# Contiguous first tiles, memory projection inside the first projection, LayerNorm in five parts, memory items over conv units

## The chip, the cores and the metric

One Trainium2 chip, all 8 cores, each running the same program on its own part of the sequence. The time is the device time of the slowest core, in microseconds (us); 2988.75 is the median of three runs (2986.3 to 2991.79). PE is the matmul engine, ACT the scalar (activation) engine, DVE the vector engine, POOL the GpSimd engine; SP issues DMAs. Each engine takes its own instructions in order, and semaphores tie them together.

## What is computed

Four layers of a streaming encoder. Core c holds 1536 frames of a prompt (1024 of its own and 512 of left context, of which 128 are dropped in each layer) and 16 frames of a sample. Cut to what matters:

```python
h = rms_norm(x, norm_g)
z = h @ w_in                          # 2048 -> 4864 columns
a_val, a_glu, a_gate, bq, bk, bv, b_gate, cq, c_gate = split(z)
mk, mv = split(rms_norm(mem, mem_norm_g) @ w_mem_kv)    # 256 memory tokens
u = a_val * sigmoid(a_glu)
c = causal_dwconv(concat(left, u))    # width 31
c = silu(layer_norm(c)) @ w_pw + b_pw
y_a = c * silu(a_gate)
y_b = windowed_attention(bq, bk, bv, sinks, bias) * silu(b_gate)
y_c = softmax(cq @ mk.T) @ mv * silu(c_gate)
x = x + concat(y_a, y_b, y_c) @ w_out
```

## The kernel before, in words

Activations lie transposed, channels on partitions. `hT` holds the normalised input (16 chunks of 128 channels by 1552 frames, bf16). Each layer treats its frames in three tiles ("thirds", `main_tiles`) of 512, 448 and 464 frames in layer 0, shrinking by 128 in all per layer. Weights come as blocks of 2048 columns per partition into a ring of six slots (`ring`); POOL issues each load when the last use of the block six places earlier is over, so a block's place in the order decides when it is asked for.

The order of work is one list, `plan(l)`, which all engines walk; each picks the steps that concern it, in the same order. A step is a tuple: `("in", m, i)` is one unit of the first projection (16 matmuls, block m, third i; m 14 to 21 are q, 22 to 29 the attention gates, 0 to 7 the conv inputs, 8 to 11 the conv gates, 30 to 33 memory queries, 34 to 37 memory gates), `key` and `vtok` are keys and token-major values, `mk` and `mv` memory keys (four blocks) and values (four blocks, two PSUM banks), `msq` and `mem` the memory's square sums and its normalisation for a layer (through `memnT` and two load buffers `mst`), `qk`, `nrm`, `tp`, `pv` an item of windowed attention, `mqk`, `mnrm`, `mtp`, `mpv` an item of memory attention (scores, normalised probabilities, transposes and their copy, value matmuls), `conv` one conv unit (31 matmuls with diagonal matrices that `dg` builds on DVE), `lna` and `lnb` LayerNorm of a third, `pw` the pointwise projection, `out` one unit of the output projection, `rstd` the inverse root mean square of the next layer's input. `bank_table` gives units of projection, memory and output three PSUM banks in rotation (0, 1, 2), attention scores and the LayerNorm sums banks 3 and 4, transposes 5 and 6, the pointwise groups 5, 6 and 7.

In layer 0 the input tiles are loaded by SP (L743), squared on ACT (L1147), summed on PE (L879), and scaled on DVE (L1393). DVE's first instruction waits for the sinks and the final scale (L777, L778), loaded behind the first three tiles. Layer 0 computes its memory keys and values after the last gate unit, the other layers at their start. The results go through two f32 staging buffers `kvs` (ACT L1173, L1180), which SP stores (L800, L803) before they can be used again; `kvs` lies in region `rd`, where the bias tables of windowed attention are loaded next (L811, L812).

At the end of a layer the output units run m = 0 to 11 over the three thirds, then m = 12 to 15 for the first third, the second, the third. DVE adds each unit's PSUM result to x (L1576), ACT squares it, POOL adds up the squares (L723). `rstd` then sums over channels on PE (L1123), ACT takes Ln and Exp (L1369, L1371), and DVE multiplies a third of `hT` in one instruction over all 16 chunks (L1589).

In the conv stage unit u has: scores of memory item u, value matmuls of item u - 1, conv unit, softmax of item u, transposes of item u. The PE waits at L1058 for ACT's copy of the transposes (L1274).

LayerNorm of a third: `lna` casts the conv output to bf16 (DVE L1536), squares it (ACT L1309), and sums both over channels on PE (L1085, L1090); `lnb` forms the variance (DVE L1544, L1547), subtracts the mean (L1550), takes Ln and Exp (ACT L1316, L1318), multiplies (DVE L1553), then for four chunks tanh and scale on ACT (L1324, L1325) and the product on DVE (L1557). Tanh, and Ln with Exp, need different ACT tables; each switch is a table load. Gate units need tanh (ACT L1241) and a product (DVE L1440) before their bank is free. The order was:

```python
st += [("lnb", 0)] + g[0][:2] + [("lna", 1)] + g[0][2:] + [("pw", 0), ("lnb", 1)]
st += g[1][:2] + [("lna", 2)] + g[1][2:] + [("pw", 1), ("lnb", 2)] + g[2] + [("pw", 2)]
```

Of the kernel before, what the change touches and what calls it, by code (L numbers as in the profile page):

```python
# [6 lines left out]
F32 = mybir.dt.float32  # L7
# [18 lines left out]
def prepare(x_prompt, x_sample, mem_prompt, cache_swa_k, cache_swa_v, cache_conv, cache_mem_k,  # L26
# [88 lines left out]
    for c in range(8):  # L115
# [6 lines left out]
        xT = np.ascontiguousarray(xw.T.reshape(KC, 128, TWS).transpose(1, 0, 2))  # L122
        maskr = np.zeros((1, 2 * 192), np.float32)
        if q == 0:
# [10 lines left out]
            xT=xT, maskr=maskr, memT=memT, ckT=ckT, cv=cv, ccT=ccT, cmkT=cmkT, cmv=cmv, w_in_r=w_in_r,  # L135
# [98 lines left out]
def unit(m, i):  # L234
    return ("in", m, i)
# [6 lines left out]
def plan(l):  # L242

    st = []
    if l == 0:
# [4 lines left out]
        rest = [unit(m, i) for m in list(range(18, 22)) + list(range(22, 30)) for i in range(3)]  # L250
        for q in range(4):
            rest.insert(3 + 4 * q, ("msq", q))
        for q in range(4):
            rest.insert(22 + 4 * q, ("mem", q, 0))
# [28 lines left out]
    for u in range(12):  # L283
# [20 lines left out]
    for k, (m, i) in enumerate(out_units()):  # L304
        st.append(("out", m, i))
        if l + 1 < L:
            if (m, i) == (13, 1):
                st.append(("rstd", 0))
            if (m, i) == (13, 2):
                st.append(("rstd", 1))  # L310
            if k in (24, 28, 32, 36):
                st.append(("mem", (k - 24) // 4, l + 1))
# [105 lines left out]
def th_table():  # L418

    no, end = {}, []  # L420
    for s in PLAN:
# [7 lines left out]
        elif kind == "lnb":  # L429
# [1171 lines left out]
```

## Time and profile before

| | us |
|---|---|
| median of three runs | 2988.75 |
| profiled execution | 2990.39 |
| its span on the slowest core (core 1) | 2988.5 |
| shortest and longest span of the eight cores | 2976.1, 2988.5 |
| PE busy | 2580.5 (86%) |
| ACT busy | 1225.5 (41%) |
| DVE busy | 1156.2 (39%) |
| POOL busy | 331.3 (11%) |

Mean granted clocks of the cores lie between 0.953 and 0.957. Busy shares in 40 equal slices of the span, in tenths (9 is 90% or more), from the page:

```profile
PE   2589699986998999998699799999789799998695
...
PEclk9799899998999999999899999999989999999797
DMA  6254522200687632220079843231069853330264
```

Each slice is 75 us. The PE row has its dips at the start, in slice 5 (end of layer 0's first projection) and near the end of each layer; DMA is fullest in the output stage of each layer. A digit only says that something is there; the stage table, the waits and the timeline say what.

### The profile page before, as it was taken

To read this page: it belongs to the slowest core of one execution; us is meant where nothing else is said; L and a number is where in the kernel's file an instruction comes from. 1 tells how busy PE (TensorE), PEld (TensorE's weight loads), DVE (VectorE), ACT (ScalarE), POOL (GpSimd) and SP (SyncE) were. 2 spreads that over 40 slices of the span, in tenths; PEclk is the share of its full clock that TensorE was granted. 3 is DMA by queue.
4 is the path that set the end of the run, shared out by engine and by line. 5 is a ranking of instruction groups with operands and counts; after the bars stand their busy time and mean duration, and the time that the engine had idled before them with its cause. 6 is when DMAs were issued, how large, how long until landed. Compare 5 with 4: busy or idle time off the path is not lost.

```text
span 2988.5 us, 51438 instructions; the slowest of 8 cores (2976.1 to 2988.5 us)
## 1 busy us (share of the span) xinstructions
PE 2580.5 (86%) x17208; PEld 1468.5 (49%) x17208; DVE 1156.2 (39%) x3422; ACT 1225.5 (41%) x3105; POOL 331.3 (11%) x454
## 2 busy tenths in 40 slices
PE   2589699986998999998699799999789799998695
PEld 1344355443444555555345455555445566556363
DVE  2222266644324015655332403565333303564324
ACT  1222267534432125764443223674443223653521
POOL 0000000000243000000024200000023200000042
PEclk9799899998999999999899999999989999999797
DMA  6254522200687632220079843231069853330264
GB/s 136 77 104 82 104 36 45 36 1 20 120 223 163 111 57 49 40 46 6 18 141 228 162 81 57 43 52 22 17 119 224 159 93 63 52 51 1 41 141 147
DMA packets 134894, 251.88 MB, mean 84 GB/s; under 512 B 23280, under 2 KB 91056, under 8 KB 134640
## 3 DMA queue, kind: packets, MB, share of 16 engines
q0 software_dynamic: 38768, 134.53, 28.4%
q1 hardware_dynamic: 75136, 82.21, 9.7%
q10 hardware_dynamic: 20736, 31.86, 2.9%
q8 instruction: 147, 2.41, 0.3%
q14 instruction: 107, 0.88, 0.1%
HBM read 337.53 MB, written 46.10 MB: 128 GB/s over the span
## 4 chain that ended last, share of the span: by engine, by line
PE 72%; DVE 7%; DMA 7%; ACT 7%; issue 5%; SPq 1%; POOL 0%; ACTq 0%; DVEq 0%; POOLq 0%
PE ps L949 36%; PE ps L1114 14%; PE ps L1071 8%; DMA ru<-xscr 2%; DMA ring<-w_in_r 2%; DMA xscr<-ru 2%; PE ps L969 2%; PE ps L936 2%; PE ps L990 2%; PE ps L992 1%; PE ps L923 1%; DVE rd L1464 1%; ACT rp L1274 1%; DVE hT L1393 1%; PE ps L1020 1%
## 5 line engine op out<-in xcount | busy, mean ns | idle before, releaser
L949 PE MATMUL ps<-hT,ring 128*128 128x448 bf16 (+8 forms) x6912 | 1263.0, 342 | 33.3 <-DVE gy L1440 28.0
L949 PEld LDWEIGHTS ps<-hT,ring 128*128 128x128 bf16 x6912 | 668.2, 99 | 576.6 <-issue 79.6
L1114 PE MATMUL ps<-gy,ring 128*128 128x448 bf16 (+6 forms) x3072 | 540.7, 339 | 14.4 <-DVE ru L1576 14.4
L1114 PEld LDWEIGHTS ps<-gy,ring 128*128 128x128 bf16 x3072 | 301.6, 98 | 253.2 <-issue 23.8
L1440 DVE SCALAR_TENSOR_TENSOR gy<-th,ps 128x448 bf16<-128x448 f32 (+6 forms) x192 | 111.4, 581 | 687.4 <-ACT th L1241 687.1
L1261 ACT ACTIVATE rp<-rd,nm 128x193 bf16<-128x193 f32 x608 | 270.2, 449 | 103.1 <-DVE nm L1464 102.9
L1071 PE MATMUL ps<-ru,rd 128*128 128x384 bf16 (+3 forms) x1488 | 264.4, 335 | 0.0
L1464 DVE CUSTOM_DVE_ANT_0 rd<-ps,rd,nsink 128x192 f32<-128x192 f32 x608 | 216.9, 413 | 112.5 <-PE ps L969 90.5
L696 POOL DMA_DIRECT2D ring<-w_in_r x152 | 80.8, 533 | 1421.5 <-PE ps L949 1079.1
L1241 ACT ACTIVATE th<-ps 128x448 f32<-128x448 f32 (+6 forms) x192 | 98.0, 511 | 338.6 <-PE ps L949 332.5
L723 POOL TENSOR_TENSOR rq<-rq,rp 128x384 f32<-128x384 f32 (+6 forms) x180 | 188.8, 1051 | 336.3 <-ACT rp L1353 273.8
L1346 ACT ACTIVATE hT<-ru,par 128x448 bf16<-128x448 f32 (+4 forms) x144 | 94.1, 653 | 296.4 <-DVE ru L1576 296.4
L1071 PEld LDWEIGHTS ps<-ru,rd 128*128 128x128 bf16 x1488 | 143.1, 97 | 106.5 <-issue 2.0
L1576 DVE TENSOR_TENSOR ru<-ps,ru 128x448 f32<-128x448 f32 (+4 forms) x144 | 86.3, 606 | 273.2 <-PE ps L1114 194.8
L1224 ACT ACTIVATE rq<-ps 128x384 bf16<-128x384 f32 (+3 forms) x96 | 48.8, 509 | 227.1 <-PE ps L949 227.1
L1477 DVE TENSOR_SCALAR rp<-rp,rden 128x192 bf16<-128x192 bf16 x616 | 124.5, 265 | 16.7
L696 POOL DMA_DIRECT2D ring<-w_out_r x64 | 35.2, 550 | 797.1 <-PE ps L949 769.8
L1280 ACT ACTIVATE rp<-ps 128x512 bf16<-128x512 bf16 x152 | 90.8, 597 | 72.2 <-PE ps L992 69.0
L1302 ACT ACTIVATE rq<-ps,par 128x448 f32<-128x448 f32 (+6 forms) x48 | 29.0, 603 | 214.1 <-PE ps L1071 127.0
L1261 ACT ACTIVATION_READ_ACCUMULATOR rp<-rd,nm 128x1 f32 x608 | 113.5, 187 | 0.0
L1085 PE MATMUL ps<-rd,onesdiv 128*128 128x448 bf16 (+6 forms) x48 | 16.4, 488 | 88.7 <-DVE rd L1536 88.7
L1494 DVE TENSOR_REDUCE nm<-ps 128x2 f32<-128x512 f32 (+1 forms) x84 | 53.9, 683 | 99.7 <-PE ps L1036 99.7
(163 smaller groups left out, 2376.8 us busy)
## 6 DMA issues: line engine op xcount, KB each, us to landing
ring<-w_in_r POOLq DMA_DIRECT2D x152, 512.0 KB, 6.1
ring<-w_out_r POOLq DMA_DIRECT2D x64, 512.0 KB, 7.4
xscr<-ru ACTq DMA_DIRECT2D x48, 224.0 KB, 6.8
ru<-xscr SPq DMA_DIRECT2D x48, 192.0 KB, 6.1
ring<-w_mk_r POOLq DMA_DIRECT2D x16, 512.0 KB, 6.8
ring<-w_mv_r POOLq DMA_DIRECT2D x16, 512.0 KB, 11.0
ru<-xscr SPq DMA_DIRECT2D x32, 224.0 KB, 7.8
ru<-xscr SPq DMA_DIRECT2D x32, 200.0 KB, 7.0
```

Source lines behind the costliest of these rows:

```text
L696: e.dma_start(out=ring[s][:, :], in_=src[l, m]).then_inc(w_land[s], 16)
L723: e.tensor_tensor(out=acc(l)[:, a0:a0 + n], in0=acc(l)[:, a0:a0 + n], in1=sqt[r % 2][:, 0:n], op=ALU.add).then_inc(sq_add, 1)
L949: mm = e.matmul(ps[:, 0:n], lhsT=w[:, kc * 128:(kc + 1) * 128], rhs=hT[:, kc, t0:t0 + n], start=(kc == 0), stop=(kc == KC - 1))
L1071: mm = e.matmul(ps[:, 0:np_], lhsT=dgs[c % 2][:, k, :], rhs=uT[:, c, t0 - 30 + k:t0 - 30 + k + np_], start=(k == 0), stop=(k == 30))
L1114: mm = e.matmul(ps[:, 0:n], lhsT=w[:, kc * 128:(kc + 1) * 128], rhs=gy[:, kc, t0 - 128:t0 - 128 + n], start=(x == 0), stop=(x == KC - 1))
L1241: e.activation(out=x[:, 0:n], in_=ps[:, 0:n], func=AF.Tanh, scale=0.5).then_inc(th_set, 1)
L1261: mm = e.activation(out=pb[no % 3][:, x, 0:193], in_=sx[s[2] % 2][:, x, 0:193], func=AF.Exp, scale=-1.0, bias=nm[no % 2][:, x:x + 1], accu ...
L1280: e.activation(out=x[:, 0:512], in_=ps[:, 0:512], func=AF.Copy)
L1346: e.activation(out=hT[:, m, t0:t0 + n], in_=x[:, 0:n], func=AF.Copy, scale=par[(l + 1) % 2][:, m:m + 1])
L1440: e.scalar_tensor_tensor(out=gy[:, gate_slot(m), t0 - 128:t0 - 128 + n], in0=x[:, 0:n], scalar=1.0, in1=ps[:, 0:n], op0=ALU.add, op1=ALU.m ...
L1464: mm = e.tensor_tensor_reduce(out=x[:, kv * 2 + p, 0:192], in0=ps[:, p * 256:p * 256 + 192], in1=bias[:, y, :], scale=-1.0, scalar=nsink[: ...
L1477: mm = e.tensor_scalar(out=p, in0=p, scalar1=rden[no % 2][:, x:x + 1], scalar2=0.5, op0=ALU.mult, op1=ALU.mult)
```

## The change

1. The input tiles of layer 0 come from a second, host-made copy `xN` in which each tile is contiguous: 8 KB per partition in one piece.
2. `mk`, `mv` and the memory's normalisation `mem` of every layer move into the projection units m 18 to 29, one block between two units. `kvs` moves to region `rp` (over the probabilities); the first softmax of a layer now waits for its stores. The bias load moves to the step of unit (14, 2). `memnT` and `mst` have one place for all layers.
3. The scaling of a third of `hT` becomes four steps `scale` of four chunks each; those of the first two thirds lie between the last output units, the others beside the first units of the next layer, whose order becomes key, value, the four q units of the first third, then the rest.
4. LayerNorm becomes `lnc` (cast and squares), `lna` (sums), `lnb` (variance, centring, Ln, Exp), `lnm` (multiplication) and `lnd` (tanh and product), placed separately.
5. Transposes and value matmuls of memory item u - 1 stand ahead of and behind conv unit u.

The core of the diff:

```diff
@@ plan
-        st += rest + [("mk", h) for h in range(4)] + [("mv",)]
-    else:
-        st += [("mk", 0), ("mk", 1), ("rstd", 2), ("mk", 2), ("mk", 3), ("mv",)]
-        st += [("key", 0), ("vtok", 0), ("key", 1), ("key", 2)] + [("vtok", g) for g in range(1, len(value_groups(l)))]
-        st += [unit(m, i) for m in list(range(14, 22)) + list(range(22, 30)) for i in range(3)]
+    else:
+        st += [("key", 0), ("scale", 1, 3), ("vtok", 0), ("rstd", 2)] + [unit(14, 0), ("scale", 2, 0), unit(15, 0), ("scale", 2, 1)]
+        st += [unit(16, 0), ("scale", 2, 2), unit(17, 0), ("scale", 2, 3), ("key", 1), ("key", 2)]
+        st += [("vtok", g) for g in range(1, len(value_groups(l)))] + [unit(m, i) for i in (1, 2) for m in (14, 15, 16, 17)]
+    rest = [unit(m, i) for m in list(range(18, 22)) + list(range(22, 30)) for i in range(3)]
+    k = 3
+    if l == 0:
         for q in range(4):
-            rest.insert(3 + 4 * q, ("msq", q))
...
+            rest.insert(k, ("msq", q))
+            k += 3
+    for q in range(4):
+        rest.insert(k, ("mem", q, l))
+        k += 3
+    for x in [("mk", h) for h in range(4)] + [("mv",)]:
+        rest.insert(k + 1, x)
+        k += 2
+    st += rest
...
         if 1 <= u <= nb:
-            st.append(("mpv", u - 1))
+            st.append(("mtp", u - 1))
         if u == 11:
-            st.append(("lna", 0))
+            st += [("lna", 0), ("lnb", 0), ("lnc", 1)]
         st.append(("conv", c, i))
         if u < nb:
             st.append(("mnrm", u))
         if i == 0 and c < 3:
             st.append(("dg", c + 1))
-        if u < nb:
-            st.append(("mtp", u))
+        if 1 <= u <= nb:
+            st.append(("mpv", u - 1))
+        if u == 9:
+            st.append(("lnc", 0))
+    st += [("lnm", 0), ("lna", 1)]
     if nb == 12:
-        st.append(("mpv", 11))
+        st.append(("mtp", 11))
+    st += [("lnd", 0), ("lnb", 1)]
     g = [[unit(8 + c, i) for c in range(4)] for i in range(3)]
-    st += [("lnb", 0)] + g[0][:2] + [("lna", 1)] + g[0][2:] + [("pw", 0), ("lnb", 1)]
-    st += g[1][:2] + [("lna", 2)] + g[1][2:] + [("pw", 1), ("lnb", 2)] + g[2] + [("pw", 2)]
+    st += g[0][:1] + ([("mpv", 11)] if nb == 12 else []) + g[0][1:] + [("pw", 0), ("lnc", 2), ("lnm", 1)]
+    st += g[1][:2] + [("lna", 2), ("lnd", 1), ("lnb", 2)] + g[1][2:] + [("pw", 1), ("lnm", 2)]
+    st += g[2][:2] + [("lnd", 2)] + g[2][2:] + [("pw", 2)]
...
+        parts = {(12, 1): [("rstd", 0)], (13, 1): [("scale", 0, 0)], (14, 1): [("scale", 0, 1)], (15, 1): [("scale", 0, 2)],
+                 (12, 2): [("scale", 0, 3), ("rstd", 1)], (13, 2): [("scale", 1, 0)], (14, 2): [("scale", 1, 1)], (15, 2): [("scale", 1, 2)]}
@@ sync
-                    e.dma_start(out=xn[k % 3], in_=xT_d[:, :, j * 128:(j + 1) * 128]).then_inc(xn_land[k % 3], 16)
+                    e.dma_start(out=xn[k % 3].rearrange("p a b -> p (a b)"), in_=xN_d[j]).then_inc(xn_land[k % 3], 16)
@@ vector, scale
+                    mm = e.tensor_tensor(out=hT[:, 4 * x:4 * x + 4, t0:t0 + n], in0=hT[:, 4 * x:4 * x + 4, t0:t0 + n],
+                                         in1=rst[:, a0:a0 + n].unsqueeze(1).to_broadcast([128, 4, n]), op=ALU.mult)
```

## Rows read from the trace of the kernel before

**Rows 1.** Stages, core 1, last core 6: us; busy PE, PEld, DVE, ACT, POOL; clock; DMA share; GB/s.

```profile
315.00:358.00 43.00, 16.53 (x106) 9.98 (x104) 4.38 (x18) 4.22 (x12) 4.76 (x9) 0.74 0.88 156
...
945.00:996.00 51.00, 38.61 (x338) 25.43 (x335) 15.51 (x11) 9.02 (x19) 8.27 (x13) 0.93 0.91 167
996.00:1136.00 140.00, 140.00 (x769) 75.06 (x768) 13.93 (x23) 27.71 (x60) 8.45 (x16) 1.00 0.38 63
...
1444.00:1524.00 80.00, 51.64 (x259) 26.11 (x256) 33.70 (x45) 43.86 (x64) 2.11 (x4) 0.83 0.19 37
...
996.00:1136.00 140.00, 140.00 (x771) 74.88 (x770) 13.99 (x24) 27.32 (x58) 8.20 (x16) 1.00 0.38 62
```

**Rows 2.** PE's waits, whole span: waiter, releaser, total us, times, longest.

```profile
PE ps L1085 <- DVE rd L1536: 88.7, 10, 11.9
...
PE ps L1058 <- ACT rp L1274: 42.0, 42, 1.3
PE ps L949 <- DVE gy L1440: 28.0, 4, 7.2
PE ps L969 <- DVE nm L1464: 23.7, 1, 23.7
...
PE ps L907 <- DMA ring<-w_mv_r: 18.6, 12, 2.4
PE ps L1114 <- DVE ru L1576: 14.4, 5, 4.2
...
PE ps L898 <- DVE ru L1576: 8.3, 3, 3.0
...
PE ps L1123 <- POOL rq L723: 7.0, 5, 2.3
...
PE ps L923 <- DMA ring<-w_in_r: 5.2, 3, 1.9
...
PE ps L907 <- ACT rd L1173: 2.8, 1, 2.8
```

**Rows 3.** Start: timeline (start, us), then DMA queues from 10 to 20 us.

```profile
5.23 24.31 SPq L743 DMA_DIRECT2D rp<-xT  x1
...
39.62 4.29 DVE L1393 SCALAR_TENSOR_TENSOR hT<-rd,par,rp 128x128 bf16<-128x128 f32 x16 [0.32 <-DVE nsink L1380]
...
q0 software_dynamic: 413, 1.48, 88.7%
q1 hardware_dynamic: 421, 0.21, 11.6%
```

**Rows 4.** Timeline of layer 1's LayerNorm stage.

```profile
1433.55 1.09 DVE L1536 CAST rd<-rq 128x1792 bf16<-128x1792 f32 x1
...
1447.49 2.02 DVE L1553 TENSOR_TENSOR rq<-rq,rk 128x1792 f32<-128x1792 f32 x1 [6.86 <-ACT rk L1318]
...
1456.37 0.63 DVE L1557 SCALAR_TENSOR_TENSOR rd<-th,rq 128x448 bf16<-128x448 f32 x1 [0.68 <-ACT rq L1325]
...
1462.54 6.22 PE L949 MATMUL ps<-hT,ring 128*128 128x448 bf16 x32
...
1473.21 0.62 DVE L1544 TENSOR_TENSOR rk<-rd 128x448 f32<-128x448 f32 x1
...
1476.60 0.58 ACT L1318 ACTIVATE rk<-rk 128x448 f32<-128x448 f32 x1
...
1479.51 1.28 ACT L1324 ACT_TABLE_LOAD   x1 [2.33 <-DVE rq L1553]
```

**Rows 5.** DMA issues: tile, engine, count, KB each, median us to landing.

```profile
ring<-w_in_r POOLq DMA_DIRECT2D x152, 512.0 KB, 6.1
...
omk<-rd SPq DMA_DIRECT2D x16, 128.0 KB, 9.2
```

**Rows 6.** DVE: the diagonals by form; one scaling of `hT` in the timeline.

```profile
L1524 DVE TENSOR_TENSOR rd<-identb,par 128x3968 bf16<-128x3968 bf16 x16 | 68.5, 4284 | 0.0
...
923.55 8.69 DVE L1589 TENSOR_TENSOR hT<-hT,rd 128x8192 bf16<-128x8192 bf16 x1 [4.08 <-ACT rd L1371]
```

More of the change, by code:

```diff
@@ L428, in th_table @@
             end.append(("in", l, s[2], s[3]))
-        elif kind == "lnb":
+        elif kind == "lnd":
             for c in range(4):
@@ L470 @@
     "p": place([("p%d" % i, [128, 4, 256], BF16) for i in range(3)] + [("pt%d" % i, [128, 1024], BF16) for i in range(2)], RP),
+    "kvs": place([("kvs%d" % i, [128, 512], F32) for i in range(2)], RP),
     "sqt": place([("sqt%d" % i, [128, 512], F32) for i in range(2)], RP),
@@ L562, in build_body @@
     rst = carve(rd, "kv", "rst")
[L563 removed]
+    kvs = [carve(rp, "kvs", "kvs%d" % i) for i in range(2)]
     kT = carve(rk, "k", "kT"); vtok = carve(rk, "k", "vtok")
@@ L631, in build_body @@
     for s in PLAN:
-        for k in [s] if s[1] == "in" and kind_of(s[2]) == "gate" else [s + (c,) for c in range(4)] if s[1] == "lnb" else []:
+        for k in [s] if s[1] == "in" and kind_of(s[2]) == "gate" else [s + (c,) for c in range(4)] if s[1] == "lnd" else []:
             th_count[k] = len(th_count) + 1
@@ L787, in _ @@
                         t = mst_order[mst_no[s] + 1]
-                        if not (t[1] == "mem" and t[2] == 0 and t[3] > 0):
+                        if t[0] == l:
                             load_mem(t)
@@ L803, in _ @@
                         e.dma_start(out=omv_o[l][:, mt, :], in_=kvs[mt][:, :]).then_inc(kv_st[mt], 16)
+                elif kind == "key" and s[2] == len(key_tiles(l)) - 1:
+                    wait_freed(e, ("key", l, s[2]))
+                    e.dma_start(out=okp_o[l], in_=k32[:, 0:128]).then_inc(key_st, 16)
+                    e.dma_start(out=oks_o[l][:, 112:128], in_=k32[:, 128:144]).then_inc(key_st, 16)
+                    if l > 0:
+                        load_mem((l, "mem", 0, l))
+                elif kind == "in" and s[2] == 14 and s[3] == 2:
+                    wait_freed(e, ("vtok", l, len(value_groups(l)) - 1))
+                    e.dma_start(out=ovp_o[l], in_=v32).then_inc(key_st, 16)
+                    e.dma_start(out=ovs_o[l][112:128, :], in_=vs32[:]).then_inc(key_st, 16)
                     if l == 0:
@@ L1318, in _ @@
                     e.activation(out=var[:, 0:n], in_=var[:, 0:n], func=AF.Exp, scale=-0.5).then_inc(lnr_set, 1)
+                elif kind == "lnd":
+                    i = s[2]
+                    t0, n = main_tiles(l)[i]
                     e.wait_ge(hpar_set, l + 1)
@@ L1550, in _ @@
                     e.tensor_tensor(out=z, in0=z, in1=mn.unsqueeze(1).to_broadcast([128, 4, n]), op=ALU.subtract).then_inc(cen_set, 1)
+                elif kind == "lnm":
+                    i = s[2]
+                    q = 3 * l + i
+                    t0, n = main_tiles(l)[i]
+                    z = cvo[:, :, t0 - 128:t0 - 128 + n]
                     e.wait_ge(lnr_set, q + 1)
@@ L1581, in _ @@
                         e.tensor_tensor(out=xfin(m)[:, t0 - 512:t0 - 512 + np_], in0=ps[:, 0:np_], in1=x[:, 0:np_], op=ALU.add).then_inc(freed(key), 1)
-                elif kind == "rstd":
-                    i = s[2]
-                    p = l - 1 if i == 2 else l
+                elif kind == "scale":
+                    i, x = s[2], s[3]
+                    p = l - 1 if i == 2 or (i == 1 and x == 3) else l
                     t0, n = main_tiles(p)[i]
```

83 lines of the change are left out of this document (32 added, 51 removed).

## The prediction

> **What bounds the kernel now.** I read the table of stages first, then the list of who waited for whom on the PE, then the timeline at the places with the longest waits. The table [rows 1] shows two kinds of stage. From 996 to 1136 us the PE is busy for all of its 140 us at a granted clock of 1.00: nothing can be gained there except by doing less. From 315 to 358, 945 to 996 and 1444 to 1524 it is busy for 16.5 of 43, 38.6 of 51 and 51.6 of 80 us, at clocks of 0.74, 0.93 and 0.83. So the PE sets the time, and what can be won is its waits (about 408 us: the span less 2580.5 us busy) and what it loses at the lower clock after them. The work that the change moves is the same before and after; the whole question is which waits vanish and which new ones come. The waits by cause are in [rows 2]. Five of them, 18.6 + 14.4 + 8.3 + 7.0 + 5.2 = 53.5 us, lie at the three changes of layer; 88.7 and 28.0 lie in the LayerNorm stages; 42.0 between conv units; 23.7 and 2.8 at the end of the first projection of layer 0.
>
> **Part 1, first x tiles.** A tile is 1 MB. Before, it is written in pieces of 512 bytes, and SP, which issues the loads, is stuck 24.31 us on the third one; only then do the sinks and the final scale go out, and the vector engine writes the first normalised tile at 39.62, right behind the instruction that waits for them [rows 3]. From 10 to 20 us the DMA engines are 88.7 + 11.6% busy, and the 421 pieces of SP's queue alternate about one to one with the 413 of the weight queue, which are eight times as large [rows 3]. With pieces of up to 8 KB each turn of SP's queue carries 16 times as much, so the three tiles should be in by about 23 us. The sinks follow in pieces of 40 bytes, one turn each, against the remaining weights: I put their landing at 30 us, an estimate between 24 (they take no turns worth counting) and 34 (the engines, nearly full in these rows, finish their total at almost the same time). Everything behind keeps its pace, since later tiles do not wait for their loads. **Gain 9 us, between 5 and 15.**
> The Trainium skill ("DMA: Bandwidth & Descriptors", Specifications) asks for at least 512 bytes per transfer for full rate, and by that rule these pieces are already long enough and the gain would be zero. The same page (Queues, rings and completion order) says that an engine takes turns between queues; the 421 to 413 pieces of [rows 3] agree with the turns, and they are why I keep 9.
>
> **Part 2, end of layer 0's projection.** Before, four stores out of two staging buffers (9.2 us each to land [rows 5]) run one after the other, then the bias tables load into the region behind them, then the first softmax can begin: 23.7 us of wait, and 2.8 us for the staging buffer [rows 2]. After, the bias loads during the first units, because its region no longer holds the staging buffers, and the stores lie some 12 units (about 40 us) ahead of the first attention item, whose softmax now waits for them. Both waits go, and with them about 3 us of low clock (0.74 in [rows 1]). New: the fourth block of value weights takes the slot of the gate block whose last unit is directly ahead of the value matmuls. The three blocks before it last 3 x 1.7 = 5.1 us; a landing takes 6.1 [rows 5] and its issue about 0.5, so the PE waits about 1.5. **Gain 28 us.** If key and value blocks waited as they do now at the layer starts (18.6 us in three layers, 6 each), it would be 22.
>
> **Part 3, changes of layer.** Before, each normalisation of a third of h is one instruction of 7 to 9 us (8.69 in [rows 6]); the vector engine can't empty the output units' PSUM banks meanwhile, and key and value weights, for which only two ring slots are free, land late under the output stage's stores. After, it is four instructions of about 2.2 us, each behind an output unit's addition of 0.6, inside the 3 us of one unit. The third normalisation runs beside the four q units (12 us) in four parts of 2 us; the key unit that needs it comes after them. The key and value weights are asked for in mid-projection, with DMA share 0.38 instead of 0.91 [rows 1]. All 53.5 us go; of the clock (0.93 in one such window) I count 8 us for three layers. New: the row sum of each of the first two thirds is read one unit (3 us) after the last addition of that third, where the chain of addition, square and GpSimd addition takes about 3.5: 0.5 us six times; in layers 1 to 3 one value block lands within 0.5 us of its use. **Gain 53.5 + 8 - 4.5 = 57 us.** The memory loads and scaling that leave the output stage hide beside 60 us of projection; if they didn't, the key unit would wait by one load, some 8 us a layer.
>
> **Part 4, memory items.** The 42.0 us of [rows 2] are 42 waits of 1.0 us for the copy of the transposed probabilities, between transposes and value matmuls. After, a conv unit of 4.2 to 6.7 us stands between them, and the copy (1.0 us) ends about 4.3 us after the item's first matmul (its maximum and four exponentials lie ahead of it), inside it. But the vector engine's building of the conv diagonals (4.28 us, three per layer in conv [rows 6]) now ends behind the next item's turn when units are short: the item's maximum, exponentials and then the copy slip by about 2 us. In layers 0 and 1 (conv units of 5.8 us and more) that is covered; I count 0.5 us three times in layer 2 and 1.3 three times in layer 3. **Gain 39 us** net, 42 less 5, plus 2 from waits of the same kind on the probabilities.
>
> **Part 5, LayerNorm.** I followed layer 1, in the new order, with the durations of [rows 4], counting from the end T of the last conv unit. The cast of the second third (1.09) waits for that unit, because it overwrites its diagonals: T + 1.2; its mean and square matmuls run at T + 1.4 to 2.9 (wait 1.0). Then three gate units of 3.0 each (6.22 for two with their tail), to T + 11.9; the fourth needs the bank of the first. That one is emptied late: the first third is multiplied by T + 3.5 (2.02); from there to its last product is 7.5 us (from 1447.49 + 2.02 to 1456.37 + 0.63 in [rows 4]); from the next third's first vector instruction to the end of its Exp 4.0 (1473.21 to 1476.60 + 0.58); then a table load 1.28, tanh 0.54 and the gate's product 0.62: T + 17.7. **The PE waits 5.8.** The second third's tail behaves alike, but there the wait falls on the fourth pointwise matmul group, whose bank waits behind the same table switch: 5.0 us. The last third costs 0.9, waiting for its own products. So 12.7 us of wait a layer take the place of (88.7 + 28.0 + 3 for the first third) / 4 = 30: about 69 us in all. The clock: layer 1's stage has 51.6 us of busy time where its columns need 46.0 at 2.4 GHz (each 448-column matmul starts 0.187 us after the last); two restarts instead of four give back about 4 us a layer. **Gain 69 + 16 = 85 us, between 45 and 105:** the lower end if a wait of the present size (88.7 / 10 = 8.9 us in [rows 2]) stays once per layer, the upper if the table switches overlap more than I let them.
>
> **The sum.** 9 + 28 + 57 + 39 + 85 = 218 us. The profiled execution took 2990.4 us (span 2988.5), so it becomes 2772; the median of the runs shown, 2988.75, is 1.6 less: **2771 us**.
>
> **The rivals.**
> A: *the LayerNorm stages stay bound by ScalarE and VectorE.* The gate units' tanh stands in ScalarE's queue behind eight activations and a table switch; if the handoffs are longer than I count, the wait moves from the mean matmul to the PSUM banks and stays half as large. For it: the chain is 16 us long and only three units stand beside it. Price 43 us: 2814.
> B: *the weights of memory keys and values stall in their new place.* Six ring slots serve one-unit blocks there. Price 6 us in each of four layers, as now, and a little clock: 2796.
> C: *the first tiles come no earlier*, as the engines are already full between 10 and 30 us: 2780.
> D, **slower**: *the pauses are what pays for the full clock.* With 190 us of pauses gone from all eight cores, the granted clock of the dense stretches could fall. The new busy time is about 2555 us; it would have to stretch by 224 us, that is the clock would have to fall below 0.92 of what it is now, before the change loses. Against it: 140 us of unbroken matmuls run at 1.00 on core 1 and on core 6 alike in [rows 1], and the other six cores have the same row.
> The Trainium skill ("TensorE: Matmul & The Clock Gate", Part 1) tells of a limiter that takes a die to 13/16 of the clock once three cores run dense matmuls; by that the dense work of 2555 us would take 3145, and the kernel 3360. By [rows 1] it doesn't act on this kernel.
>
> **How the numbers follow.** The parts as computed: 0.71. A: 0.14. B: 0.07. C alone: 0.05. D: 0.02. Something smaller in between: 0.01. The forecast's own spread, from the bounds of parts 1 and 5, is 2740 to 2806; reaching to A with 20 us for small new waits gives **2738 to 2835**. About 0.2% (6 us) is what a measurement of this kernel can tell from no change. All cases but D are far beyond it: faster 0.97, same 0.01, slower 0.02.
>
> **What would show it.** The first normalised tile before 31 us (part 1). No wait before the first attention item of layer 0 (part 2). No normalisation of h over 2.3 us, no wait for value weights over 2 us (part 3). The 42 waits for the copied probabilities gone, a few of about 1 us left in layers 2 and 3, each behind a building of diagonals (part 4). In each LayerNorm stage one wait of 5 to 6 us ahead of the fourth gate unit and one of about 5 inside the second pointwise group, none over 2 us at the mean matmuls; stages of 62 to 68 us in layers 0 and 1 where they were 90 and 80 (part 5). The forecast fails if PE's waits come to more than 250 us where I expect about 216, or if the rows of dense stretches show a clock below 1.00.

## The result and the profile after

The changed kernel takes 0.9434 [0.9416, 0.9453] of the time before. Its profiled execution took 2817.3 us (span 2815.7 on core 2, 2802.6 on the shortest), beside 2990.4 before: 173 us less, where 218 were forecast. The median of its four executions, 2863.18 us (2817.27 to 3150.13), contains disturbed ones, in which the cores of one die show mean clocks down to 0.83 while the other die keeps 0.97; the ratio leaves them out, and undisturbed it takes about 2820. The forecast of 2771 was 49 us too low by this, and 45 by the profiled execution (2817.3 against 2772). It lies inside its range.

From the page (busy time by engine; busy tenths in 40 slices, now of 70 us):

```profile
PE 2556.4 (91%) x17157; PEld 1469.0 (52%) x17208; DVE 1153.9 (41%) x3449; ACT 1227.3 (44%) x3105; POOL 339.4 (12%) x454
...
PE   2579899998999999999899999999899999999895
...
```

Busy time is 2556 us (forecast: 2555). The deep dips at the ends of the layers are gone; what is left between the start and the last slice are single 8s. So the time that the PE works came out about as worked out, and most of what is missing lies in its waits: 2815.7 - 2556.4 = 259 us instead of 216. (This profile holds 17157 of the 17208 matmuls; a_same, the same kernel with all of them recorded, has 2561.3 us busy of 2812.9, so 252 us of waits.) Both are over the 250 us that the prediction had named as the sign of its failing. The PE's waits over the whole span (waiter, releaser, total us, times, longest):

```profile
PE ps L878 <- ACT rd L1146: 48.9, 12, 20.5
PE ps L948 <- DVE gy L1447: 21.8, 4, 5.7
PE ps L989 <- DVE rp L1484: 19.0, 38, 0.9
PE ps L1100 <- ACT rp L1342: 16.4, 4, 4.2
PE ps L906 <- DMA ring<-w_mv_r: 15.2, 4, 4.7
...
PE ps L1057 <- ACT rp L1275: 9.9, 6, 2.6
PE ps L887 <- ACT gy L1159: 9.3, 4, 4.0
PE ps L1122 <- POOL rq L725: 5.8, 6, 1.3
...
PE ps L935 <- DVE hT L1605: 5.4, 2, 2.8
...
PE ps L948 <- DMA ring<-w_in_r: 5.1, 3, 4.0
PE ps L1084 <- DVE rd L1543: 5.0, 4, 1.4
...
PE ps L968 <- DVE nm L1471: 2.8, 1, 2.8
```

The mean matmuls' 88.7 us [rows 2] have shrunk to 5.0 (L1084) and the 23.7 us ahead of layer 0's attention to 2.8 (L968); the copied probabilities have fallen from 42 waits to 6, the output units' banks (14.4 + 8.3) to none. New are the rows of L1100 (pointwise groups) and `hT` L1605 (scaling by parts), and the value weights still cost 15.2 us, four times at nearly 4 instead of twelve times at 1.5.

Where the time was won, stretch by stretch, from the first matmuls of each stage in the timelines of both kernels (us):

| stretch | before | after | gained | forecast |
|---|---|---|---|---|
| start to the first key unit | 54.4 | 49.2 | 5.2 | 9 |
| layer 0's projection, to its first conv unit | 528.7 | 514.8 | 13.9 | 28 |
| output and next projection, three times | 1547.9 | 1515.5 | 32.4 | 57 |
| conv and LayerNorm stages, four times | 705.9 | 586.8 | 119.1 | 39 + 85 |
| layer 3's output | 151.7 | 149.5 | 2.2 | - |
| sum (span) | 2988.5 | 2815.7 | 172.8 | 218 |

Two rows hold 39 of the missing 45 us of span. For the three changes of layer, busy and idle can be taken apart, from the busy time of the PE in each stretch (us; idle is the stretch less busy):

| from the first output unit of | stretch | busy | idle | stretch after | busy | idle |
|---|---|---|---|---|---|---|
| layer 0 | 558.59 | 538.81 | 19.8 | 543.65 | 533.20 | 10.4 |
| layer 1 | 514.30 | 490.29 | 24.0 | 507.56 | 490.88 | 16.7 |
| layer 2 | 474.99 | 444.34 | 30.6 | 464.31 | 442.65 | 21.7 |

Busy time fell by 5.6, -0.6 and 1.7 = 6.7 us (forecast 8 for the clock). Idle time fell from 74.4 to 48.8, by 25.6 where 49 were forecast. The 53.5 us of old waits did go, but 26.9 us of new ones came, where 4.5 had been counted: 10.6 for value weights, 5.1 for the next unit's weights, 5.4 for the scaling, 5.8 for the square sums.

### The profile page after: what moved, and what is told of

It is laid out like the page before. It is cut to its first block, busy times and chain, and to the rows that moved or that the text cites. A ratio compares the mean times of both kernels' runs of the same rounds, so it can differ in the third digit from the quotient of the medians.

```text
span 2815.7 us, 51464 instructions; the slowest of 8 cores (2802.6 to 2815.7 us)
## 1 busy us (share of the span) xinstructions
PE 2556.4 (91%) x17157; PEld 1469.0 (52%) x17208; DVE 1153.9 (41%) x3449; ACT 1227.3 (44%) x3105; POOL 339.4 (12%) x454
## 4 chain that ended last, share of the span: by engine, by line
PE 79%; DVE 7%; issue 5%; ACT 4%; DMA 4%; POOL 0%; SPq 0%; DVEq 0%; ACTq 0%; POOLq 0%
PE ps L948 36%; PE ps L1113 18%; PE ps L1070 8%; PE ps L935 2%; PE ps L968 2%; PE ps L989 2%; PE ps L991 2%; DVE rd L1471 1%; DVE hT L1400 1%; PE ps L922 1%; DMA ring<-w_mv_r 1%; PE ps L1019 1%; ACT th L1331 1%; DMA fpar<-fparams 1%; PE ps L1100 1%
## 5 line engine op out<-in xcount | busy, mean ns | idle before, releaser
L948 PE MATMUL ps<-hT,ring 128*128 128x448 bf16 (+8 forms) x6884 | 1265.7, 342 | 35.8 <-DVE gy L1447 21.8
L1113 PE MATMUL ps<-gy,ring 128*128 128x384 bf16 (+6 forms) x3059 | 534.1, 337 | 0.7
L725 POOL TENSOR_TENSOR rq<-rq,rp 128x384 f32<-128x384 f32 (+6 forms) x180 | 196.0, 1089 | 298.5 <-ACT rp L1360 237.0
L1223 ACT ACTIVATE rq<-ps 128x384 bf16<-128x384 f32 (+3 forms) x96 | 48.8, 509 | 227.9 <-PE ps L948 227.9
L1295 ACT ACTIVATE rp<-ps,nm 128x256 bf16<-128x256 f32 (+1 forms) x168 | 77.3, 471 | 77.6 <-DVE nm L1501 77.6
L1495 DVE TENSOR_TENSOR gy<-ps,gy 128x512 bf16<-128x512 f32 (+1 forms) x80 | 53.6, 670 | 94.8 <-PE ps L1019 94.7
L1408 DVE SCALAR_TENSOR_TENSOR gy<-gy,par,memr 128x256 bf16<-128x256 f32 x64 | 26.5, 479 | 158.8 <-DMA gy<-memT 97.2
```

The source lines that it names most:

```text
L725: e.tensor_tensor(out=acc(l)[:, a0:a0 + n], in0=acc(l)[:, a0:a0 + n], in1=sqt[r % 2][:, 0:n], op=ALU.add).then_inc(sq_add, 1)
L948: mm = e.matmul(ps[:, 0:n], lhsT=w[:, kc * 128:(kc + 1) * 128], rhs=hT[:, kc, t0:t0 + n], start=(kc == 0), stop=(kc == KC - 1))
L1113: mm = e.matmul(ps[:, 0:n], lhsT=w[:, kc * 128:(kc + 1) * 128], rhs=gy[:, kc, t0 - 128:t0 - 128 + n], start=(x == 0), stop=(x == KC - 1))
```

## The experiments

Each kernel ran beside the kernel before on the same chip. The column "against the change" is the difference of its ratio from 0.9429 (the changed kernel in a_same), times 2985 us. The interval of a ratio is worth 4 to 8 us either way (21 for c_ln), so differences under some 8 us are not resolved by the ratios; where one is read, a trace has to carry it.

| run | ratio to before | against the change, us |
|---|---|---|
| a_same, the change again | 0.9429 [0.9413, 0.9446] | 0 |
| a_x, old tile loads | 0.9455 [0.9428, 0.9482] | +8 |
| a_ln, old LayerNorm order | 0.9719 [0.9704, 0.9735] | +87 |
| a_mem, old memory items | 0.9557 [0.9534, 0.958] | +38 |
| b_snk, sinks first | 0.9383 [0.936, 0.9405] | -14 |
| b_mv, memory values later | 0.9392 [0.9371, 0.9413] | -11 |
| b_dg, diagonals in halves | 0.941 [0.9389, 0.9431] | -6 |
| c_ln, variance behind the pointwise groups | 0.9334 [0.9264, 0.9404] | -28 |
| d_vb, first values and bias load later | 0.9424 [0.9406, 0.9443] | -1 |
| e_scale, scaling in one piece | 0.9481 [0.9458, 0.9504] | +15 |
| e_l0, layer 0's memory projection at its end | 0.9463 [0.9448, 0.9477] | +10 |
| b_all, five of these together | 0.9181 [0.9169, 0.9194] | -74 |

### One part undone at a time

**a_same** is the changed kernel unaltered, as the base of the differences.

> The changed kernel once more, as the yardstick of its group. From its first profile: 2817 to 2824 us, ratio to the kernel before 0.943. If that was a lucky placement of the profile, it would differ by more than 0.2%.

2814.4 us, ratio 0.9429: the result stands. Its value-weight waits came to 11.9 us, its unit-weight waits to 7.3 (15.2 and 5.1 above): the split differs, the sum hardly.

The profiles of four kernels that hold all 17208 matmuls, so that busy time and waits can be set side by side (us):

| run | span | PE busy | waits |
|---|---|---|---|
| a_same | 2812.9 | 2561.3 | 251.6 |
| a_x | 2812.8 | 2560.8 | 252.0 |
| a_ln | 2896.9 | 2571.2 | 325.7 |
| a_mem | 2853.4 | 2570.4 | 283.0 |

**a_x** takes back part 1 alone.

```diff
-                    e.dma_start(out=xn[k % 3].rearrange("p a b -> p (a b)"), in_=xN_d[j]).then_inc(xn_land[k % 3], 16)
+                    e.dma_start(out=xn[k % 3], in_=xT_d[:, :, j * 128:(j + 1) * 128]).then_inc(xn_land[k % 3], 16)
```

> The changed kernel with the old loads of the first tiles (pieces of 512 bytes), all else new. My theory: part 1 is worth only the shift of the landing of the final scale, 39.1 to 33.8 us in the two profiles, so this kernel is 5 us slower than the changed one (2823 where that has 2818), and its first normalised tile begins near 39.6 us. Rival (the shift is made up later, as the projection waits for memory tiles and weights anyway): no difference, within 1 us. Second rival (the 9 us of the prediction): 9 us slower.

8 us slower by ratio, with overlapping intervals; the spans of the two profiled executions (2812.8 and 2812.9) don't differ at all. The trace is sharper at the start. DVE's first two instructions behind its constants (start, us; in brackets the idle time and its releaser), of a_x and then of the profile after:

```profile
37.51 0.18 DVE L1387 TENSOR_SCALAR nsink<-snk 128x40 f32<-128x40 f32 x1 [35.77 <-DMA fpar<-fparams]
38.01 4.29 DVE L1400 SCALAR_TENSOR_TENSOR hT<-rd,par,rp 128x128 bf16<-128x128 f32 x16 [0.32 <-DVE nsink L1387]
```

```profile
33.92 0.18 DVE L1387 TENSOR_SCALAR nsink<-snk 128x40 f32<-128x40 f32 x1 [32.19 <-DMA fpar<-fparams]
34.42 4.29 DVE L1400 SCALAR_TENSOR_TENSOR hT<-rd,par,rp 128x128 bf16<-128x128 f32 x16 [0.32 <-DVE nsink L1387]
```

The first normalised tile comes 3.6 us earlier here and 4.8 earlier in a_same (33.18), and in both kernels it waits for the small tables, not for x: the tables land at 33.9 instead of the forecast's 30. Beside a_same the lead is 4.8 us at the first key unit (52.77 and 47.94), 3.6 at the first conv unit (561.30 and 557.71) and gone at the end. So the 5 us at the start are shown, but not that the kernel keeps them: the rival "made up later" is open.

**a_ln** takes back part 5 alone.

```diff
-            st += [("lna", 0), ("lnb", 0), ("lnc", 1)]
+            st += [("lnc", 0), ("lna", 0)]
...
+    for i in range(3):
+        st += [("lnb", i), ("lnm", i), ("lnd", i)] + g[i][:2]
+        st += [("lnc", i + 1), ("lna", i + 1)] if i < 2 else []
+        st += g[i][2:] + [("pw", i)]
```

> The changed kernel with the five LayerNorm steps put back in the old order (cast, squares and sums together, variance to product together, after the conv units). My theory, the prediction's part 5: 85 us slower, 2903 us; the waits for the cast at the mean matmuls are back (about 88 us in 10 waits), the waits inside the second pointwise group (16 us) gone. Rival (the new waits in the stage eat most of the gain, price 43): 40 us slower, 2858 us.

87 us slower: by the table of profiles above 74 us of waits and 10 of busy time. The old waits are back at their old sizes (88.7 and 28.0 in [rows 2]), here in the waits of a_ln:

```profile
PE ps L1081 <- DVE rd L1540: 91.5, 11, 11.9
...
PE ps L945 <- DVE gy L1444: 27.6, 4, 6.9
```

**a_mem** takes back part 4 alone.

```diff
-            st.append(("mtp", u - 1))
+            st.append(("mpv", u - 1))
...
-            st.append(("mpv", u - 1))
+            st.append(("mtp", u))
```

> The changed kernel with the memory items in the old order (value matmuls of item u-1 ahead of conv unit u, transposes of item u behind it). My theory, the prediction's part 4: 39 us slower less what the traces show me to have undercounted (9.9 us of waits in layers 2 and 3 instead of 5): 34 us, 2852 us, with 42 waits of 1.0 us for the copy of the transposes. Rival (the waits hide others that would come anyway, as the vector engine is late for the next item): 20 us or less.

38 us slower: 31 us of waits and 9 of busy time. The waits of a_mem have the row of 42 again:

```profile
PE ps L1057 <- ACT rp L1275: 40.9, 42, 1.1
```

**e_scale** undoes the cutting of the scaling, its first part now doing all 16 chunks.

```diff
-                    mm = e.tensor_tensor(out=hT[:, 4 * x:4 * x + 4, t0:t0 + n], in0=hT[:, 4 * x:4 * x + 4, t0:t0 + n],
...
+                    if x == 0:
+                        e.tensor_tensor(out=hT[:, :, t0:t0 + n], in0=hT[:, :, t0:t0 + n],
```

> The changed kernel with each third of hT scaled by one vector instruction again, at the place of its first part; the memory projection stays where the change put it. Theory, the scaling half of part 3: the output units' banks fill up behind an instruction of 7 to 9 us, PE waits of 3 to 5 us for the vector engine's addition come back, about twice per change of layer, and the next layer's first units wait for the last third: 25 us slower, 2840 us (ratio 0.951). Rival (the banks and the slack of the new order cover it, and part 3's gain came from the weights alone): under 8 us.

15 us slower, between the two. The long instruction and the additions that then run late, in the timeline of e_scale, and the row of its waits that grew from 5.8:

```profile
861.17 8.68 DVE L1606 TENSOR_TENSOR hT<-hT,rd 128x8192 bf16<-128x8192 bf16 x1
...
869.77 1.69 DVE L1592 TENSOR_TENSOR ru<-ps,ru 128x448 f32<-128x448 f32 x3
```

```profile
PE ps L1122 <- POOL rq L725: 16.1, 9, 4.9
```

Three additions run back to back behind the 8.68 us. The output units' banks themselves never made the PE wait; the lateness is paid at the square sums.

**e_l0** puts layer 0's memory keys and values back to the end of its projection and leaves the early bias load.

```diff
-        rest.insert(k + 1, x)
+        if l == 0:
+            rest.append(x)
+        else:
+            rest.insert(k + 1, x)
```

> The changed kernel with the memory keys and values of layer 0 behind its last gate unit again, the bias tables still loaded early; layers 1 to 3 as changed. Theory, from the change's part 2: the first softmax now waits for the stores of the staging buffers (about 15 us of PE wait where the kernel before had 23.7 with the bias load behind them), and the 3 to 5 us wait for value weights goes: 12 us slower, 2826 us (ratio 0.947). Rival (the move was worth its whole 28 us in layer 0, and what is missing lies elsewhere): 25 us slower.

10 us slower. With the projection and its stores back in their old place, three waits stand ahead of the first attention item: 6.3 and 5.6 us at its scores and probabilities and 5.2 for a staging buffer (L909), 17.1 in all where the kernel before had 23.7 + 2.8 = 26.5 [rows 2]. By difference some 9 us were the bias load behind the stores. The waits of e_l0 (the first row is 19.0 in the change):

```profile
PE ps L992 <- DVE rp L1487: 24.7, 39, 5.6
...
PE ps L971 <- DVE nm L1474: 6.3, 1, 6.3
...
PE ps L909 <- ACT rp L1175: 5.2, 1, 5.2
```

### One suspected wait taken away at a time

**b_snk** issues the sinks and the final scale ahead of the first tiles.

```diff
+            e.dma_start(out=snk[:], in_=sinks_d.rearrange("l p c -> p l c")).then_inc(const_land, 16)
+            e.dma_start(out=fpar[:], in_=fparams_d).then_inc(const_land, 16)
             load_norm(0)
```

> The changed kernel with the loads of the sinks and the final scale issued ahead of the first three tiles instead of behind them. Theory: the start is bound by the landing of those two small tables, behind all else on SP's queue (33.8 us in the profile), not by the tiles, whose first one is normalisable at 17.2 us; the first normalised tile then begins near 18 us and the kernel gains 15 us, ratio 0.938 where the changed kernel has 0.943. Rival (the tiles themselves land late once the small pieces go first, and the third is needed at 28 us): 5 to 8 us.

14 us faster. The timeline of b_snk:

```profile
5.76 0.18 DVE L1387 TENSOR_SCALAR nsink<-snk 128x40 f32<-128x40 f32 x1 [4.03 <-DMA fpar<-fparams]
...
17.08 4.29 DVE L1400 SCALAR_TENSOR_TENSOR hT<-rd,par,rp 128x128 bf16<-128x128 f32 x16 [11.13 <-ACT rp L1153]
```

The tables are there at 5.8 instead of 33.9, and the first tile is written at 17.1, bound now by its own square sums.

**b_mv** moves the memory values three units back, so that their fourth block no longer asks for the slot of the unit directly ahead.

```diff
-    for x in [("mk", h) for h in range(4)] + [("mv",)]:
+    for x in [("mk", h) for h in range(4)]:
...
+    rest.insert(k + 4, ("mv",))
```

> The changed kernel with the memory value matmuls three projection units later, the keys where they are. Theory: the 12 to 15 us of waits for value weights (one per layer, 3 to 4.7 us) come from asking for one value block two or three steps ahead of its use, while it takes 8 to 9 us to land; with three units between they vanish, and with them about 1 us of low clock each: 16 us faster, ratio 0.9375. Rival (the ring is short of slots there anyway, so the waits only move to the projection blocks behind): the waits for projection weights grow from 5 to over 12 us and the gain is 5 us or less.

11 us faster, with intervals that just touch. The value-weight row is gone, but the wait for the following units' weights has grown from 5 to 7 us to this, in the waits of b_mv:

```profile
PE ps L949 <- DMA ring<-w_in_r: 12.1, 3, 5.8
```

So the block's place in the ring was the cause of its own wait, and a part of the time is now waited for the blocks behind it. That these land late because the DMA engines are loaded there is argued; no run tried it alone.

**d_vb** moves the first value group of layers 1 to 3 behind a unit, and the bias load behind the memory tiles.

```diff
-        st += [("key", 0), ("scale", 1, 3), ("vtok", 0), ("rstd", 2)] + [unit(14, 0), ("scale", 2, 0), unit(15, 0), ("scale", 2, 1)]
+        st += [("key", 0), ("scale", 1, 3), ("rstd", 2)] + [unit(14, 0), ("vtok", 0), ("scale", 2, 0), unit(15, 0), ("scale", 2, 1)]
...
+                    if kind == "mem" and s[2] == 0:
...
+                        e.dma_start(out=bias.rearrange("p a b -> p (a b)"), in_=bias_d).then_inc(bias_land, 16)
```

> The changed kernel with the first value group of layers 1 to 3 behind unit (14, 0), and the bias tables loaded at the memory's first normalisation instead of ahead of its loads. Theory: the two waits of 2.8 us for the scaling of the second third in layers 2 and 3 vanish, and the wait of 3 to 4 us at the first square sum of the memory in layer 0 falls to 2: 7 us faster, ratio 0.9405. Rival (these are short waits whose time is lost again in later ones): no difference.

No difference. The waits aimed at did fall (hT L1605 from 5.4 to 2.6, L887 from 9.3 to 7.1), but with the value group gone from ahead of it, `rstd` reads the last third's square sums sooner and waits for them; the waits of d_vb:

```profile
PE ps L1123 <- POOL rq L725: 10.5, 9, 3.1
```

Waits of 1 to 3 us were traded for others of 1 to 3 us.

**b_dg** builds each set of diagonals in two halves (16 and 15 of the 31 taps), over two conv units.

```diff
-        if i == 0 and c < 3:
-            st.append(("dg", c + 1))
+        if i < 2 and c < 3:
+            st.append(("dg", c + 1, i))
```

> The changed kernel with each building of the diagonals split in two instructions of about 2.2 us, one behind each of two conv units. Theory: the six waits of up to 2.6 us for the copied probabilities in layers 2 and 3 (9.9 us) come from the 4.3 us instruction ahead of the next item's maximum; split, the second item still meets the second half, so at most one of about 0.5 us stays each: 7 us faster, ratio 0.9405. Rival (ScalarE's exponentials set that wait, not the diagonals): no difference.

6 us faster, with overlapping intervals. The trace settles the waits, though not the size of the gain: of six waits of 9.9 us for the copied probabilities, the waits of b_dg have one left:

```profile
PE ps L1057 <- ACT rp L1275: 0.5, 1, 0.5
```

**c_ln** moves the variance and Exp (`lnb`) of the second and last third behind the pointwise group that stood behind them, so that the product of the third before comes first on ScalarE and VectorE.

```diff
-    st += [("lnd", 0), ("lnb", 1)]
+    st += [("lnd", 0)]
...
+    st += g[0][:1] + ([("mpv", 11)] if nb == 12 else []) + g[0][1:] + [("pw", 0), ("lnc", 2), ("lnb", 1), ("lnm", 1)]
+    st += g[1][:2] + [("lna", 2), ("lnd", 1)] + g[1][2:] + [("pw", 1), ("lnb", 2), ("lnm", 2)]
```

> The changed kernel with the variance, Ln and Exp of the second third moved behind the first pointwise group, and that of the last third behind the second. Theory: the waits of 5.2 to 5.7 us at the fourth gate unit and of 4.1 inside the second pointwise group (38 us in all) come from the table switch that stands ahead of the gates' tanh on ScalarE; with it behind them both vanish, and about 4 us per layer come back ahead of the last pointwise group: 25 to 30 us faster, ratio 0.934. Rival (ScalarE and VectorE are simply full in this stage, so the wait comes back whole in another place): 5 us or less.

28 us faster (34 by the profiles' spans, 2781.3 and 2815.7), with a wide interval. Both waits of the LayerNorm stage that the forecast had named (21.8 and 16.4 us) are gone but for 1.1 us, and smaller ones stand in their place at the pointwise matmuls themselves, 20.7 us where there were 5.3 (the same row in the change): some 15 of the 38 us came back. A row of c_ln's waits, and the PE in layer 1's stage:

```profile
PE ps L1100 <- DVE rd L1573: 20.7, 8, 3.0
```

```profile
1367.80 6.22 PE L948 MATMUL ps<-hT,ring 128*128 128x448 bf16 x32
1375.98 4.87 PE L1100 MATMUL ps<-rd,wpw 128*128 128x448 bf16 x16 [1.97 <-DVE rd L1573]
```

**b_all** is b_snk, b_mv, b_dg, c_ln and d_vb in one kernel.

> All repairs together: small tables first, memory values three units later, the two variance steps behind the pointwise groups, diagonals in two halves, first value group one unit later, bias tables later. If each removes its own wait, the gains add up: 14 + 11 + 32 + 1 + 7 = 65 us below the changed kernel, 2750 us (ratio 0.921). If they share what they remove, or the denser work costs clock in the stretches where the PE doesn't pause, it stays above 2770.

Median 2740.9 us (2735.6 to 2743.3), 74 us below the changed kernel and 8.2% below the one before: faster than both cases of its expectation. The single gains come to 60 us, so the pieces don't get in each other's way. The page of b_all, and a dense stretch of it (from:to, us; busy PE, PEld, DVE, ACT, POOL; clock; DMA share; GB/s):

```profile
PE 2539.8 (93%) x17157; PEld 1463.3 (53%) x17208; DVE 1154.9 (42%) x3465; ACT 1227.9 (45%) x3105; POOL 338.8 (12%) x454
```

```profile
996.00:1100.00 104.00, 103.64 (x677) 54.88 (x676) 50.94 (x226) 54.31 (x170) 4.22 (x8) 1.00 0.26 42
```

Busy time fell by another 17 us with the same matmuls, beside a higher mean clock (0.978 to 0.981 over the cores); in the dense stretch the granted clock is 1.00.

## Why the prediction was right, and where it was not

The direction, the range and the large terms held; the forecast gain was 45 us too large. Of the signs that the prediction had named, these came:

- the 42 waits gone, with a few left behind the building of diagonals;
- no wait over 2 us at the mean matmuls;
- in each LayerNorm stage one wait of 5 to 6 us at the fourth gate unit, with 4.1 us instead of 5 inside the second pointwise group;
- 62.3 us for layer 1's stage (62 to 68 forecast).

These did not:

- the first tile before 31 us: 34.4;
- no wait ahead of layer 0's attention: 2.8 us;
- no part of the scaling over 2.3 us: 2.99 at most;
- no wait for value weights over 2 us: 4.7 at most;
- 62 to 68 us for layer 0's stage: 69.2;
- waits of no more than 250 us in all: 259.

By the time alone, 2820 us is nearest to rival A's 2814; only the traces tell that it came about in another way. The forecast's own spread, 2740 to 2806, is not what the bounds of parts 1 and 5 add up to (2745 to 2815). The measured time lies outside both, and inside the stated range only by the 20 us that it adds for small new waits.

**Part 5, LayerNorm: right in place, and in size as a sum.** 85 forecast, 87 by a_ln. Its two terms were 69 us of waits and 16 of clock; the profiles have 74 of waits and 10 of busy time. Layer 1's stage, which the forecast had followed from T, the end of the last conv unit, took 62.3 us (62 to 68 forecast). Its timeline, T being 1357.7:

```profile
1357.79 1.09 DVE L1543 CAST rd<-rq 128x1792 bf16<-128x1792 f32 x1 [2.72 <-PE ps L1076]
...
1359.14 0.92 PE L1084 MATMUL ps<-rd,onesdiv 128*128 128x448 bf16 x4 [1.32 <-DVE rd L1543]
...
1367.80 0.63 DVE L1573 SCALAR_TENSOR_TENSOR rd<-th,rq 128x448 bf16<-128x448 f32 x1 [0.68 <-ACT rq L1332]
...
1375.10 4.87 PE L948 MATMUL ps<-hT,ring 128*128 128x448 bf16 x16 [5.21 <-DVE gy L1447]
```

The cast waits for the last conv unit, the mean matmuls wait 1.3 us (1.0 forecast), and the fourth gate unit waits 5.2 (5.8 forecast) for a bank that is emptied only after the first third's products, the second third's Ln and Exp and two table loads (1.28 us each): at T + 17.4, where T + 17.7 was forecast (its terms add up to 17.4). The wait inside the second pointwise group is the row of L1100: 16.4 us in four, 4.1 each (5.0 forecast). With the mean matmuls (5.0 in four) and the stage's own products (5.3) the four stages wait 48.5 us; 4 x 12.7 = 51 were counted. Rival A, half the gain, is refuted: no wait at the mean matmuls is over 2 us. c_ln shows that the cause was the named one, the second third's `lnb` ahead of the gate's tanh: moved back, both waits vanish, with 15 us of others in their place.

**Part 4, memory items: the mechanism right, the size by two errors that cancel.** 39 forecast, 38 by a_mem. Only 31 of these are waits; the other 9 us are busy time, a term that the forecast put at nothing here. The same matmuls take 154.6 us in layer 0's conv and LayerNorm stages of a_mem and 150.6 in a_same's, 140.0 and 137.0 in layer 1's; why is open. Of the 42 us, 9.9 stayed instead of the 5 counted, in layers 2 and 3 as forecast (3.7 and 6.2 us instead of 1.5 and 3.9), each behind a building of diagonals; the conv and LayerNorm stages together gave 119 of 124. Layer 3:

```profile
2579.18 4.29 DVE L1531 TENSOR_TENSOR rd<-identb,par 128x3968 bf16<-128x3968 bf16 x1
2583.98 1.28 DVE L1501 TENSOR_REDUCE nm<-ps 128x2 f32<-128x512 f32 x2
...
2587.87 0.61 PE L1057 MATMUL ps<-rp,mvb 128*128 128x128 bf16 x8 [1.80 <-ACT rp L1275]
```

The item's maximum waits for the 4.29 us on DVE; what was too small is the slip that the conv unit does not cover. b_dg, which halves the instruction, shows that it is the cause.

**Part 1, first tiles: the tiles came early, the tables did not.** 9 forecast, 5.2 by the stage table, 3.6 to 4.8 by the first tile beside a_x, at the lower bound of 5. The failed term is the landing of the sinks: 30 estimated, 33.9 measured, at the upper of the two bounds. SP now issues the two tables at 2.93 and 3.81 us instead of 29.58 and 34.56, and the first tile is there for ACT at 8.8 us instead of 15.7. But the tables' pieces take one turn each, and these turns, which the lower bound of 24 held not worth counting, are what the landing waits for. The DMA queues from 20 to 30 us, in the profile after (pieces, MB, share of the engines):

```profile
q0 software_dynamic: 434, 1.57, 96.7%
q1 hardware_dynamic: 433, 0.02, 5.8%
```

SP's 433 pieces carry 0.02 MB, so they are the tables', one for each of the 434 weight pieces. b_snk shows how much more lay there: 14 us, for one moved pair of loads. By the 512 bytes that the Trainium skill ("DMA: Bandwidth & Descriptors", Specifications) asks for, the gain would have been zero; the first tile's 3.6 to 4.8 us stand against that, and against rival C as far as the start goes; over the whole kernel a_x does not decide.

**Part 2, end of layer 0's projection: 28 forecast, 13.9 measured.** The step that failed is the price of the new waits, 1.5 us. The 26.5 us of old ones did go. The waits shown under the result have three terms in place of that price. The fourth value block costs 4.7 us instead of 1.5. The first softmax, thought covered by 40 us of units, costs 2.8. The memory's square sums cost 9.3 instead of 7.2, because their tiles now stand in SP's queue behind the bias load that moved ahead of them (d_vb, with the load behind them, has 7.1); the forecast had not asked what is queued behind the moved load. And the 3 us of clock did not come back (busy time 443.4 us before, 443.0 after, and 443.8 in a_same, which has all matmuls recorded): the new waits are spread, and the granted clock falls a little over a longer stretch. A stretch before and two after (columns as above; between these two, 262 to 300 us at 0.96); before, all from 175 to 315 us had 1.00 and only the wait of 23.7 us its 0.74 [rows 1]:

```profile
175.00:262.00 87.00, 79.79 (x407) 39.38 (x407) 5.51 (x11) 20.56 (x43) 8.98 (x17) 1.00 0.65 121
...
175.00:262.00 87.00, 77.16 (x373) 37.47 (x379) 10.55 (x23) 19.48 (x38) 6.65 (x13) 0.96 0.71 141
...
300.00:345.00 45.00, 41.68 (x198) 19.77 (x201) 11.62 (x35) 10.53 (x28) 2.12 (x4) 0.92 0.40 77
```

The size is not sharp: a_same, the same kernel, gained 18.9 us in this row instead of 13.9, with 3.1 us at the fourth value block and 8.4 at the square sums.

**Part 3, changes of layer: 57 forecast, 32.4 measured.** Here, too, the step that failed is "New", 4.5 us counted and 26.9 found. The largest term is rival B's, the value weights in their new place. The forecast took 6.1 us for a landing, the median of all loads [rows 5], and a DMA share of 0.38, that of before's quiet stretch. But the change itself puts the memory blocks, each used by a single unit, the staging stores and the memory tiles into that stretch. In layer 1 its share reads (stretch, as above):

```profile
985.00:1022.00 37.00, 32.80 (x186) 18.02 (x185) 5.98 (x14) 6.06 (x12) 4.61 (x10) 1.00 0.97 161
```

and the loads issued in layer 0's (tile, queue, count, KB, median us to landing) take half as long again:

```profile
ring<-w_in_r POOLq DMA_DIRECT2D x6, 512.0 KB, 9.8
ring<-w_mv_r POOLq DMA_DIRECT2D x4, 512.0 KB, 9.3
```

The load and its use, in layer 0's timeline:

```profile
284.11 0.53 POOL L698 DMA_DIRECT2D ring<-w_mv_r  x1 [2.60 <-PE ps L948]
...
293.44 3.48 PE L906 MATMUL ps<-ring,gy 128*128 128x512 bf16 x8 [4.69 <-DMA ring<-w_mv_r]
```

From issue to use 9.3 us, of which the three blocks between still covered 4.6: the 4.7 us of wait follow, where a landing of 6.1 had given 1.5. The rival's mechanism is right; its price of 6 us a layer was 3 to 4.7, with 5.1 more for unit weights over the three layers. It and the forecast were not either-or: the parts' other gains came along with it.

The second term, 5.4 us at `hT` L1605, was missed altogether: in layer 2 the first group of values (four tiles of 128 frames) reaches frame 768, past the end of the first third of `hT` at 704, and in layer 3 frame 896, past 768; so both need the last part of the second third, which is queued just ahead. In layer 2:

```profile
1564.77 4.92 DVE L1605 TENSOR_TENSOR hT<-hT,rd 128x1792 bf16<-128x1792 bf16 x2
...
1569.94 2.29 PE L935 MATMUL ps<-ring,hT 128*128 128x128 bf16 x20 [2.81 <-DVE hT L1605]
```

The third, the square sums, 5.8 against 3, is a size. The 8 us of clock came to 6.7, or 5.4 by a_same. That cutting the scaling pays is shown by e_scale (15 us of it); how the other 17 us divide between earlier key weights and freed banks was not tried alone.

**Rival D**, a lower clock once the pauses are gone, is refuted: 103.64 busy microseconds of 104 at a granted clock of 1.00 in b_all, which has 57 us fewer pauses than the changed kernel. In the changed kernel, 920 to 985 us are busy to the last microsecond at 1.00. One fully busy stretch is below it (2320 to 2358 us, at 0.94); it stands right behind waits of 3.0 and 4.0 us for weights, as the 0.64 of layer 1's LayerNorm stage stands behind its wait of 5.21.

The mean granted clock rose from 0.953 to 0.957 before to 0.971 to 0.975, and to 0.978 to 0.981 in b_all. The limiter to 13/16 of which the Trainium skill tells ("TensorE: Matmul & The Clock Gate", Part 1) would have given 3360 us; the executions compared here don't show it, as no core's mean clock in them is below 0.95.

## What to carry to other kernels

Price a moved load by the landing time in the stretch that it goes to, with what the change itself adds there, not by the median over the kernel: 6.1 against 9.3 us made most of the miss here. For each instruction that moves, ask what now stands behind it in its queue; two small tables issued ahead of three large loads were worth 14 us, the large loads' contiguous copy some 5 at the start, which the whole time does not resolve. And where long waits are replaced by many of 3 to 5 us, count the clock as not given back: in layer 0 none of its 3 us came.

## What the runs showed that was not expected

- Two tables in 40-byte pieces, issued behind 3 MB on the same queue, land at 33.9 us, and at 5.8 us when issued first (the profile after, and b_snk).
- After a wait of 5.21 us, 16 matmuls of 448 columns took 4.87 us, at a granted clock of 0.64 (1375.1 to 1379.8 us), a mean of the levels 1.2 and 2.4 GHz; the 32 of c_ln without a wait ahead took 6.22, or 3.1 for 16. Even the 1.97 us wait of c_ln is followed by 4.87, at 0.63 (1376.0 to 1380.6 us). Both waits cost 1.8 us more than themselves; the 1.32 us wait at layer 1's mean matmuls did not lower the clock (1.00 from 1360.7 to 1369.8 us).
- Removing 5.4 us of waits at one place (d_vb) gave nothing, as the chain from the last output unit to its square sum was then read earlier and waited for instead.
